# The band mask of four attention heads: added by a TensorE product into the scores' PSUM bank instead of by VectorE on the way to SBUF

## The chip, the cores and the metric

The kernel runs on one core of a Trainium2 chip. The metric is the device time of one execution in microseconds; the profile gives beside it the span from the first to the last recorded instruction. A core has five engines with queues of their own: TensorE (PE, its weight loads listed as PEld), VectorE (DVE), ScalarE (ACT), GpSimd (POOL) and SyncE (SP), which here issues DMA transfers. Matrix products are written into PSUM, eight banks of 128 partitions by 512 fp32 numbers; the other operands lie in SBUF. The engines wait for each other through semaphores.

## The reference, cut to what matters

Two networks of two layers each run one behind the other on 256 tokens of width 1024. The second has, in each layer, a projection, two convolutions, eight attention heads in two kinds of four, an output projection and a mixture of 16 experts. The change touches the first kind, attention in a window of 128 positions around each query, joined with attention to 256 context tokens and a sink logit:

```
s_loc = jnp.einsum('bnqkgd,bnjkd->bnkgqj', qb, kw).astype(jnp.float32) * scale
s_ctx = jnp.einsum('bnqkgd,bckd->bnkgqc', qb, kc).astype(jnp.float32) * scale
...
valid = (kpos >= 0) & (kpos < s) & (jnp.abs(qpos - kpos) <= WINDOW)
s_loc = jnp.where(valid[None, :, None, None], s_loc, -jnp.inf)
...
p = jax.nn.softmax(jnp.concatenate([s_loc, s_ctx, sl], axis=-1), axis=-1)
```

The second kind of heads sees all 512 keys without a mask. With 256 tokens the window cuts off only two corners of a head's 256 by 256 local scores.

## The kernel before

Every engine has its program written out by hand, in one function per engine; the order of the work is the order of the code. Waits and signals are put between them by helpers: `open_bank` (the function inside the TensorE program) makes TensorE wait until a bank's last user has given it free (`bank_free`), `bank_full` tells the readers that a bank is filled, `after` waits for a named event.

A head is a "unit", a dictionary made by `unit` (line 506). For the second network `block2_units` (line 537) makes four masked heads (numbers 0 to 3, those with `bias`) and four unmasked ones for the 256 tokens; in its first layer eight more follow for the context tokens. A head of the first eight has 512 keys: 256 local ones and 256 of the context. Its scores fill two banks, one for each tile of 128 queries; in a bank the local keys stand in columns 0 to 255 and the context keys in 256 to 511. Heads alternate between banks 4, 5 and banks 2, 3.

A head goes through these steps:

- `scores` (TensorE, line 815): two fp32 products into each of two banks (line 824). In the profile an fp32 product is two records.
- `maxima` (VectorE, line 2377): the largest score of each query. A masked head first adds the mask while it moves the scores to SBUF (line 2389 for the local keys, line 2391 for the rest, which is scaled only), gives the bank free, and takes the maximum from SBUF (line 2394). An unmasked head takes it from the bank itself. Lines 2399 to 2402 scale the maximum where that is still to do, compare it with the sink and negate it.
- `exps` (ScalarE, line 1803): the exponential with its sum (line 1817) and that of the sink (line 1823). A masked head's comes from SBUF; an unmasked head's from the bank, which ScalarE then gives free.
- `normalise` (VectorE, line 2405): the probabilities (line 2412).
- `turn` (TensorE, line 828): eight transposes of the probabilities (line 836), evicted by ScalarE (line 1766).
- `values` (TensorE, line 840): the product with the values (line 847), evicted by VectorE (`output`, line 2429).

TensorE's `attend` (line 851) takes for each i the scores of head i+2, the turn of head i, the values of head i-1. In the second network the scores of heads 0 and 1 stand ahead of that, then the projections ac0 and ac1 (line 1188, 16 records each), then transposes for a convolution (line 1286); ah0 and ah1, the last two chunks of the same projection, stand behind the turn of head 0 and the values of head 0. ah0 takes the bank that ScalarE gives free after the Silu of line 2203. GpSimd's short convolution (lines 1700 to 1705) starts when ah1 is evicted (line 2192), and the later heads' outputs are held back until it is through.

The mask `winmask` is a constant in SBUF, 128 partitions by two tiles of 256 numbers, 0 inside the window and -1e30 outside. `ident` is the 128x128 identity that the transposes use.

Of the kernel before, what the change touches and what calls it, by code (L numbers as in the profile page):

```python
# [219 lines left out]
def build(nc, w, out, table, stop=None):  # L220
# [5 lines left out]
    unit_at, n = {}, 0  # L226
# [18 lines left out]
    with ExitStack() as ctx:  # L245
        def sb(name, shape):
            return ctx.enter_context(nc.sbuf_tensor(name, shape, F32))
# [15 lines left out]
        sink = sb("sink", [P, DEPTH, N_HEADS])  # L263
# [18 lines left out]
        def con(name):  # L282
            at, n = CONSTS[name]
            return const[:, at:at + n]
# [12 lines left out]
        ident = con("ident")  # L297
# [92 lines left out]
        def ctx_hat(t):  # L390

            return xT[:, 4 * (t - 2):4 * (t - 2) + 4, 0:SEQ]
# [110 lines left out]
        block = ctx.enter_context(nc.Block())  # L503


        def unit(stage, i, q, k, scale, v, y, keys=256, bias=None, sink_at=None, size=512, parts=None):

            return dict(deep=4 if size == 1024 and i not in (2, 3) else 2, key=(stage, i), n=i, q=q, k=k, scale=scale, v=v, y=y, keys=keys, bias=bias, sink=sink_at, size=size, parts=parts)

        def half(t, c, j, n0=0, n=SEQ):  # L510
            return t[64 * j:64 * j + 64, c, n0:n0 + n]

        na_units = [unit("na", h, [half(b_qkT, h // 2, h % 2)], [[half(b_qkT, 4 + h // 2, h % 2)]], 64 ** -0.5,
                         [b_v[:, kb, 64 * h:64 * h + 64] for kb in range(2)],
                         [(y1T[64 * (h % 2):64 * (h % 2) + 64, 4 + h // 2, :], 64 * (h % 2))],
                         bias=nab[:, :, h, :], parts=[tuple(v[64 * (h % 2):64 * (h % 2) + 64, 4 + h // 2] for v in (x_hi, y1_lo))]) for h in range(B_HEADS)]
# [8 lines left out]
        def probsT_of(u):  # L525

            return area(2048 + u["n"] % 2 * u["size"], u["keys"] // P, 256)

        ml_units = [unit("ml", h, None, None, P ** -0.5, [a_v[:, kb, P * h:P * h + P] for kb in range(2)],
                         [(y1T[:, h, :], 0)], parts=[(x_hi[:, h], y1_lo[:, h])]) for h in range(A_HEADS)]  # L530
        diff_units = [unit("diff", h, None, None, 64 ** -0.5, [v_rows[:, kb, P * h:P * h + P] for kb in range(2)],
                           [(y1T[:, h, :], 0)]) for h in range(C_HEADS)]

# [3 lines left out]
        def block2_units(layer):  # L537
            us = []
            for s in range(2 if layer == 0 else 1):
                for kind in range(2):  # L540
                    for h in range(N_HEADS):
                        kv = h // 2
                        tok = [0, SEQ] if s == 0 else [SEQ]
                        us.append(unit(f"mix{layer}", len(us), [half(qk, 4 * kind + h % 2, kv, SEQ * s)],
                                       [[half(qk, 4 * kind + 2, kv, t)] for t in tok], HD ** -0.5,
                                       [v2[:, t // P + i, kind, 64 * kv:64 * kv + 64] for t in tok for i in range(2)],
                                       [(y_hi[64 * (h % 2):64 * (h % 2) + 64, 2 * kind + h // 2, SEQ * s:SEQ * s + SEQ], 64 * (h % 2))],
                                       keys=256 * len(tok), size=1024, bias=con("winmask").rearrange("p (t k) -> p t k", t=2)
                                       if (kind, s) == (0, 0) else None, sink_at=sink[:, layer, h:h + 1] if kind == 0 else None))
            return us  # L550

# [19 lines left out]
        def _(pe):  # L571
            def open_bank(key, b):
                fills[key] = (b, filled[b] + 1)
                if filled[b]:
                    pe.wait_ge(bank_free[b], filled[b])
                filled[b] += 1
                return bank[b]
# [3 lines left out]
            def dense_bank(key):  # L581
                dense[0] += 1
                return open_bank(key, dense[0] % 4)
# [37 lines left out]
            def passes(dst, w_parts, x_parts, first, last):  # L621

                (w_hi, w_lo), (v_hi, v_lo) = w_parts, x_parts
                pe.matmul(dst, w_hi, v_hi, start=first, stop=False)  # L624
                pe.matmul(dst, w_lo, v_hi, start=False, stop=False)  # L625
                return pe.matmul(dst, w_hi, v_lo, start=False, stop=last)  # L626
# [182 lines left out]
            def x_parts(c):  # L809
                return x_hi[:, c], x_lo[:, c]  # L810
# [4 lines left out]
            def scores(u):  # L815
                parts = 1 if u["keys"] == 256 else 2
                for part in range(parts):
                    b = open_bank(("s",) + u["key"] + (part,), 4 + u["n"] % 2 if parts == 1 else (4, 2)[u["n"] % 2] + part)
                    for t in (range(2) if parts == 1 else [part]):
                        for kb in range(len(u["k"])):  # L820
                            at = 256 * (t if parts == 1 else kb)
                            nk = len(u["k"][kb])
                            for c in range(nk):
                                mm = pe.matmul(b[:, at:at + 256], u["q"][c][:, t * P:t * P + P], u["k"][kb][c],  # L824
                                               start=(c == 0), stop=(c == nk - 1))
                    mm.then_inc(bank_full[fills[("s",) + u["key"] + (part,)][0]], 1)

            def turn(u):
# [50 lines left out]
            for kind in range(2):  # L879
                g = dense_bank(("gates", kind))  # L880
                for d in range(2):
                    for c in range(KC):
                        at = slice(8 * kind + 4 * d, 8 * kind + 4 * d + 4)
                        mm = passes(g[0:4, 256 * d:256 * d + 256], (gate_w_hi[:, c, at], gate_w_lo[:, c, at]), x_parts(c),
                                    c == 0, c == KC - 1)
# [5 lines left out]
            for kind in range(2):  # L891
                for d in range(2):
                    for t in range(2):
                        at = 4 * (4 * kind + 2 * d + t)
                        mm = pe.transpose(g[:, at:at + 4], g_max[:, 2 * kind + d, t * P:t * P + P], ident[0:4, 0:4])
# [91 lines left out]
            for layer in range(DEPTH):  # L987
                if layer == 1:
# [9 lines left out]
                    for b in range(4):  # L998
                        project_T(("odd_in", b), x_parts)
                        for j in range(2):  # L1000
                            i = 2 * b + j
# [95 lines left out]
                if layer == DEPTH - 1:  # L1097
# [3 lines left out]
                    for j in range(4):  # L1101
                        b = open_bank(("hc", j), 4 + j)
                        for c in (2 * j, 2 * j + 1):
                            for t in (2, 3):
                                at = 256 * (c % 2) + P * (t - 2)
                                mm = pe.transpose(b[:, at:at + P], ctx_hat(t)[:, c // 2, P * (c % 2):P * (c % 2) + P], ident)
# [9 lines left out]
            for layer in range(DEPTH):  # L1116
# [121 lines left out]
                for blk, n0, n1 in IN2_BLOCKS:  # L1238
                    wb = wb0 if (layer, blk) == (0, "b") else w_block(("in2", layer, blk))
                    if blk in "dc":  # L1240
# [11 lines left out]
                        if blk == "d":  # L1252
                            gate_rows_of(0)
                            pe.wait_ge(*after("spread", layer))
                            b = dense_bank(("refold", layer))
                            for j in range(2):
                                for s in range(seqs):
                                    at = KC * (2 * j + s)
                                    mm = pe.matmul(b[:, at:at + KC], spread[:, 2 * j + s].rearrange("p c r -> p (c r)"), col8[:, :], start=True, stop=True)
                            for s in range(seqs):  # L1260
                                at = 4 * KC + NE * s
                                mm = pe.matmul(b[:, at:at + NE], con("ones"), shifted[:, s, 0, :], start=True, stop=True)
                            mm.then_inc(*filled_now(("refold", layer)))
                    elif blk == "ab":
                        chunk("ab0", wb, 0)
                        rotations(("ck0", "dq0", "dq1"))
                        turn_conv()
                        rotations(("dk0",))
                        chunk("ab1", wb, P)
                        us = block2_units(layer)  # L1270
                        pe.wait_ge(*after("rope_out", ("qk", layer, "dk0")))
                        for u in us[:2]:
                            scores(u)
                        chunk("ac0", wb, 2 * P)
                        chunk("ac1", wb, 3 * P)
                    elif blk == "b" and layer:
                        for name, at in CHUNKS.items():
                            if n0 <= at < n1:
                                chunk(name, wb, at - n0)
# [3 lines left out]
                for c in range(2):  # L1283
                    b = open_bank(("ub", layer, c), (7, 0)[c])
                    for t in tiles:
                        mm = pe.transpose(b[:, P * t:P * t + P], u_rows[:, t, P * c:P * c + P], ident)
# [40 lines left out]
                for nb in range(2):  # L1327
                    wb = w_block(("out2", layer, nb))
                    for t in tiles:
                        b = dense_bank(("out2", layer, nb, "out", t))  # L1330
                        for c in range(KC):
                            src = y_lo[:, c] if c < 2 else yb[:, c - 2] if c < 4 else y_hi[:, c - 4]
                            mm = pe.matmul(b[:, :], src[:, t * P:t * P + P], wb(c), start=(c == 0), stop=(c == KC - 1))  # L1333
# [3 lines left out]
                        k = nb * n_half + t  # L1337
# [10 lines left out]
                b = dense_bank(("affT", layer))  # L1348
                for t in range(T2):
                    mm = pe.transpose(b[0:R, P * t:P * t + P], aff[:, t].rearrange("p s e -> p (s e)")[:, 0:R], ident)  # L1350
# [4 lines left out]
                b = dense_bank(("posT", layer))  # L1355
                for t in range(T2):
                    mm = pe.transpose(b[:, 64 * t:64 * t + R], picked[0:R, P * t:P * t + P], ident[0:R, 0:R])
# [1775 lines left out]
```

## Time and profile before

| what | us |
|---|---|
| median of three runs | 2422.75 |
| the three runs | 2411.51, 2422.75, 2423.61 |
| the profiled execution | 2422.05 |
| its span | 2420.2 |
| TensorE busy | 2194.9 (91% of the span) |
| VectorE busy | 752.2 (31%) |
| ScalarE busy | 634.4 (26%) |
| GpSimd busy | 739.4 (31%) |

The shares of busy time are an average over stages with different limits. In the chain of work that ended last TensorE holds 65% of the span, DMA 20%, VectorE 7% and ScalarE and GpSimd 3% each. The masked heads are met twice, in the second network's two layers, so what they cost has to be read there: from the chain in order of time, from what each engine waited for, and from the granted clock in short stretches (1.00 is TensorE's full clock of 2.4 GHz, 0.50 the lower level of 1.2 GHz).

### The profile page before, as it was taken

To read this page: it belongs to the slowest core of one execution; us is meant where nothing else is said; L and a number is where in the kernel's file an instruction comes from. 1 tells how busy PE (TensorE), PEld (TensorE's weight loads), DVE (VectorE), ACT (ScalarE), POOL (GpSimd) and SP (SyncE) were. 2 spreads that over 40 slices of the span, in tenths; PEclk is the share of its full clock that TensorE was granted. 3 is DMA by queue.
4 is the path that set the end of the run, shared out by engine and by line. 5 is a ranking of instruction groups with operands and counts; after the bars stand their busy time and mean duration, and the time that the engine had idled before them with its cause. 6 is when DMAs were issued, how large, how long until landed. Compare 5 with 4: busy or idle time off the path is not lost.

```text
span 2420.2 us, 32871 instructions
## 1 busy us (share of the span) xinstructions
PE 2194.9 (91%) x13382; PEld 1354.8 (56%) x13382; DVE 752.2 (31%) x1440; ACT 634.4 (26%) x925; POOL 739.4 (31%) x624
## 2 busy tenths in 40 slices
PE   7998999999799999999999999999889996888886
PEld 7876789878687898865543333333257642222221
DVE  4864220122622212377523222222147420010101
ACT  3544333434544334212512000010022420000001
POOL 7665367897283777710300000000000200000000
PEclk9999999999899999999999999999999998999997
DMA  9433759755157697441215899999962369999997
GB/s 299 140 118 126 261 199 317 244 179 178 36 182 254 208 324 241 143 177 39 86 53 209 341 427 429 429 429 428 424 232 78 134 277 423 427 428 429 429 428 307
DMA packets 151381, 635.98 MB, mean 263 GB/s; under 512 B 7816, under 2 KB 14216, under 8 KB 120920
## 3 DMA queue, kind: packets, MB, share of 16 engines
q1 hardware_dynamic: 148224, 623.78, 66.4%
q0 software_dynamic: 2608, 9.25, 1.3%
q8 instruction: 86, 1.41, 0.2%
q10 hardware_dynamic: 424, 1.22, 0.2%
q14 instruction: 39, 0.32, 0.0%
HBM read 633.17 MB, written 1.05 MB: 262 GB/s over the span
## 4 chain that ended last, share of the span: by engine, by line
PE 65%; DMA 20%; DVE 7%; ACT 3%; POOL 3%; issue 2%; SPq 1%; DVEq 0%; ACTq 0%; POOLq 0%
PE bank L1375 14%; PE bank L624 9%; PE bank L626 9%; PE bank L625 9%; DMA ring<-in_w_gate 9%; DMA ring<-in_w_up 8%; PE bank L1188 4%; PE bank L1333 3%; DMA ring<-in_w_down 3%; PE bank L847 2%; PE bank L1197 2%; PE bank L970 2%; POOL ring_r L1639 2%; PE bank L824 1%; PE bank L1205 1%
## 5 line engine op out<-in xcount | busy, mean ns | idle before, releaser
L1375 PE MATMUL bank<-ring,arena 128*32 128x512 f32 x4424 | 657.4, 630 | 120.6 <-DMA ring<-in_w_gate 53.9
L1639 POOL TENSOR_TENSOR ring_r<-ring,ring_r 128x512 fp32r<-128x512 f32 (+1 forms) x468 | 575.2, 1274 | 294.4 <-ACT ring_r L1734 265.6
L1375 PEld LDWEIGHTS bank<-ring,arena 128*32 128x32 f32 x4424 | 192.7, 115 | 560.3 <-issue 536.6
L624 PE MATMUL bank<-ring_r 128*128 128x256 f32 (+1 forms) x1504 | 463.4, 308 | 14.2 <-POOL ring_r L1639 8.6
L626 PE MATMUL bank<-xT_r,ring_r 128*128 128x256 f32 x1248 | 354.9, 284 | 0.0
L625 PE MATMUL bank<-ring_r 128*128 128x256 f32 x1104 | 312.9, 283 | 0.0
L624 PEld LDWEIGHTS bank<-ring_r 128*128 128x128 f32 x1504 | 289.8, 193 | 37.4 <-issue 18.0
L1734 ACT ACTIVATE ring_r<-ring 128x2048 fp32r<-128x2048 f32 (+1 forms) x119 | 216.7, 1827 | 289.2 <-DMA ring<-in_ffn_w_gu 141.2
L626 PEld LDWEIGHTS bank<-xT_r,ring_r 128*128 128x128 f32 x1248 | 240.1, 192 | 0.0
L625 PEld LDWEIGHTS bank<-ring_r 128*128 128x128 f32 x1104 | 211.6, 192 | 0.7 <-issue 0.5
L1668 POOL TENSOR_TENSOR arena<-const 128x1024 f32<-128x1024 f32 x6 | 12.0, 2003 | 594.8 <-DVEq L2288 525.5
L1766 ACT ACTIVATE arena<-bank 128x512 f32<-128x512 f32 (+1 forms) x144 | 83.7, 581 | 260.6 <-PE bank L836 71.9
L2256 ACT ACTIVATE arena<-bank 128x512 f32<-128x512 f32 x24 | 13.0, 594 | 489.2 <-PE bank L1375 489.2
L2969 DVE TENSOR_TENSOR x<-x,bank 128x512 f32<-128x512 f32 x80 | 52.2, 683 | 212.5 <-PE bank L1452 212.2
L1188 PE MATMUL bank<-xT,ring 128*128 128x512 f32 (+1 forms) x320 | 112.4, 509 | 3.9 <-ACTq L2204 1.9
L1639 POOL TENSOR_TENSOR spare_r<-spare,ring_r 128x512 fp32r<-128x512 f32 x76 | 100.6, 1364 | 11.9 <-ACT ring_r L1734 7.2
L1188 PEld LDWEIGHTS bank<-xT,ring 128*128 128x128 f32 x320 | 64.1, 203 | 47.8 <-issue 38.6
L2944 DVE TENSOR_TENSOR arena<-bank,arena 128x512 f32<-128x512 f32 x24 | 15.4, 685 | 234.1 <-PE bank L1375 234.1
L626 PE MATMUL bank<-ring_r 128*128 128x512 f32 x208 | 84.5, 406 | 0.0
L624 PE MATMUL bank<-ring_r,arena_r 128*128 128x512 f32 (+1 forms) x208 | 79.2, 381 | 2.2 <-POOL ring_r L1639 1.8
L1700 POOL TENSOR_TENSOR arena<-arena 128x512 f32<-128x512 f32 (+1 forms) x4 | 3.8, 952 | 246.4 <-ACTq L1772 246.2
L625 PE MATMUL bank<-ring_r,arena_r 128*128 128x512 f32 (+1 forms) x208 | 78.5, 378 | 0.0
(356 smaller groups left out, 2720.3 us busy)
## 6 DMA issues: line engine op xcount, KB each, us to landing
ring<-in_w_gate SPq DMA_DIRECT2D x52, 2048.0 KB, 17.2
ring<-in_w_up SPq DMA_DIRECT2D x52, 2048.0 KB, 17.3
ring<-in_w_down SPq DMA_DIRECT2D x40, 2048.0 KB, 18.1
ring<-in_ada_w SPq DMA_DIRECT2D x41, 1024.0 KB, 7.5
ring<-in_w_down SPq DMA_DIRECT2D x41, 1024.0 KB, 18.2
ring<-in_ffn_w_gu SPq DMA_DIRECT2D x35, 1024.0 KB, 5.6
ring<-in_w_up SPq DMA_DIRECT2D x18, 1024.0 KB, 8.7
ring<-in_w_gate SPq DMA_DIRECT2D x17, 1024.0 KB, 5.0
```

The source lines that it names most:

```text
L624: pe.matmul(dst, w_hi, v_hi, start=first, stop=False)
L625: pe.matmul(dst, w_lo, v_hi, start=False, stop=False)
L626: return pe.matmul(dst, w_hi, v_lo, start=False, stop=last)
L847: mm = pe.matmul(b[p0:p0 + dv, 256 * i:256 * i + 256], u["v"][kb][:, i * dv:(i + 1) * dv], probsT_of(u)[:, kb, :], start=(kb == 0), stop=( ...
L970: mm = pe.matmul(b[32 * j:32 * j + 32, :], scT[:, UK * h + k, :], ws[j][:, k], start=(h == 0 and k == 0), stop=(h == 1 and k == UK - 1))
L1188: mm = pe.matmul(b[:, 0:n], wb(c)[:, at:at + P], xT[:, c, 0:n], start=(c == 0), stop=(c == KC - 1))
L1333: mm = pe.matmul(b[:, :], src[:, t * P:t * P + P], wb(c), start=(c == 0), stop=(c == KC - 1))
L1375: mm = pe.matmul(dst[nb][CAP * b:CAP * b + CAP, :], src[:, c, CAP * b:CAP * b + CAP], rooms[b % G], start=bi_first, stop=bi_last)
L1639: pool.tensor_tensor(lo[:, c], whole[:, c], hi_of(u)[:, c, 0:n], ALU.subtract).then_inc(*signal("w_lo", (u, c)))
L1734: act.activation(hi_of(u)[:, 0:kc, 0:n_col], room_of(slot)[:, 0:kc, 0:n_col], ACT.Copy).then_inc(*signal("w_hi", u))
L1766: link(act.activation(dst, src, func))
L2969: dve.tensor_tensor(xs, xs, bank[bank_at][:, :], ALU.add).then_inc(m["sum_free"], 1)
```

## The change

The masked heads carry their mask as `mask` and no longer as `bias`. `scores` adds one product per bank: the identity as weights, the mask's 256 columns for that tile of queries as the moving operand, accumulated onto the local scores. With no `bias` a masked head then takes the unmasked heads' branches in `maxima` and `exps`, whose code is not touched: the maximum is read from the bank, the scale is applied to the maximum (one small instruction more, since these heads have a sink) and inside the exponential, and ScalarE gives the bank free. The mask is added ahead of the scaling by 1/8 and not behind it; -1e30 is far below any score either way.

```
-        def unit(stage, i, q, k, scale, v, y, keys=256, bias=None, sink_at=None, size=512, parts=None):
+        def unit(stage, i, q, k, scale, v, y, keys=256, bias=None, sink_at=None, size=512, parts=None, mask=None):
...
-                                       keys=256 * len(tok), size=1024, bias=con("winmask").rearrange("p (t k) -> p t k", t=2)
+                                       keys=256 * len(tok), size=1024, mask=con("winmask").rearrange("p (t k) -> p t k", t=2)
                                        if (kind, s) == (0, 0) else None, sink_at=sink[:, layer, h:h + 1] if kind == 0 else None))
...
                             for c in range(nk):
+                                masked = u["mask"] is not None and kb == 0
                                 mm = pe.matmul(b[:, at:at + 256], u["q"][c][:, t * P:t * P + P], u["k"][kb][c],
-                                               start=(c == 0), stop=(c == nk - 1))
+                                               start=(c == 0), stop=(c == nk - 1 and not masked))
+                            if masked:
+                                mm = pe.matmul(b[:, at:at + 256], ident, u["mask"][:, t, :], start=False, stop=True)
                     mm.then_inc(bank_full[fills[("s",) + u["key"] + (part,)][0]], 1)
```

On TensorE, at the scores of heads 0 and 1 in the second network's first layer, stood before:

```order
L824 MATMUL bank4<-arena 128x256 [waits bank_free4,rope_out]
L824 MATMUL bank4<-arena 128x256
L824 MATMUL bank5<-arena 128x256 [waits bank_free5]
L824 MATMUL bank5<-arena 128x256
L824 MATMUL bank2<-arena 128x256 [waits bank_free2]
L824 MATMUL bank2<-arena 128x256
L824 MATMUL bank3<-arena 128x256 [waits bank_free3]
L824 MATMUL bank3<-arena 128x256
```

and now, where line 825 is the score product of line 824 and line 828 the mask's:

```order
L825 MATMUL bank4<-arena 128x256 [waits bank_free4,rope_out]
L828 MATMUL bank4<-const 128x256
L825 MATMUL bank4<-arena 128x256
L825 MATMUL bank5<-arena 128x256 [waits bank_free5]
L828 MATMUL bank5<-const 128x256
L825 MATMUL bank5<-arena 128x256
L825 MATMUL bank2<-arena 128x256 [waits bank_free2]
L828 MATMUL bank2<-const 128x256
L825 MATMUL bank2<-arena 128x256
L825 MATMUL bank3<-arena 128x256 [waits bank_free3]
L828 MATMUL bank3<-const 128x256
L825 MATMUL bank3<-arena 128x256
```

One product per bank is new, 16 in the kernel; the waits are the same.

On VectorE, at the maxima of head 3 in the first layer (line 2401 is the comparison with the sink, 2402 the negation), stood before:

```order
L2389 SCALAR_TENSOR_TENSOR arena<-bank2,const 128x256 [waits bank_full2,bank_full1]
L2391 TENSOR_SCALAR arena<-bank2 128x256 [waits dve_step]
L2394 TENSOR_REDUCE small<-arena 128x1 [waits dve_step]
L2389 SCALAR_TENSOR_TENSOR arena<-bank3,const 128x256 [waits bank_full3,dve_step]
L2391 TENSOR_SCALAR arena<-bank3 128x256 [waits dve_step]
L2394 TENSOR_REDUCE small<-arena 128x1 [waits dve_step]
L2401 TENSOR_SCALAR small<-small,sink 128x2 [waits dve_step]
L2402 TENSOR_SCALAR small<-small 128x2 [waits dve_step]
```

and now, three lines further down in the file:

```order
L2397 TENSOR_REDUCE small<-bank2 128x1 [waits bank_full2,bank_full1]
L2397 TENSOR_REDUCE small<-bank3 128x1 [waits bank_full3,dve_step]
L2402 TENSOR_SCALAR small<-small 128x2 [waits dve_step]
L2404 TENSOR_SCALAR small<-small,sink 128x2 [waits dve_step]
L2405 TENSOR_SCALAR small<-small 128x2 [waits dve_step]
```

Eight instructions are now five; the wait for the turn of head 1 (`bank_full1`) has stayed.

On ScalarE, at the exponentials of heads 2 and 3 in the first layer, with the table load that stands ahead of them, stood before:

```order
L1817 ACT_TABLE_LOAD [waits act_step,bank_full1]
L1817 ACTIVATE arena,small<-arena,small 128x512 [waits nmax]
L1817 ACTIVATE arena,small<-arena,small 128x512 [waits act_step]
...
L1817 ACTIVATE arena,small<-arena,small 128x512 [waits act_step,bank_full1,nmax]
L1817 ACTIVATE arena,small<-arena,small 128x512 [waits act_step]
```

and now:

```order
L1820 ACT_TABLE_LOAD [waits act_step,bank_full4,bank_full1]
L1820 ACTIVATE arena,small<-bank4,small 128x512 [waits nmax]
L1820 ACTIVATE arena,small<-bank5,small 128x512 [waits act_step,bank_full5]
...
L1820 ACTIVATE arena,small<-bank2,small 128x512 [waits act_step,bank_full2,bank_full1,nmax]
L1820 ACTIVATE arena,small<-bank3,small 128x512 [waits act_step,bank_full3]
```

The source is a bank, and the scores' own semaphores are waited for as well.

## Rows read from the trace of the kernel before

**Rows 1.** Busy tenths of the DMA engines in the page's 40 slices.

```profile
DMA  9433759755157697441215899999962369999997
```

**Rows 2.** VectorE's line of the mask addition: count, ns min/median/max, first and last start.

```profile
L2389 DVE SCALAR_TENSOR_TENSOR arena<-bank,const x16: 423/424/425, 1134.6 to 1888.4; 128x256 f32<-128x256 f32 x16
```

**Rows 3.** Timeline, VectorE, head 3, first layer: start, us, instruction [idle before <-releaser].

```profile
1162.49 0.42 DVE L2389 SCALAR_TENSOR_TENSOR arena<-bank,const 128x256 f32<-128x256 f32 x1 [4.91 <-PE bank L836]
...
1163.52 0.69 DVE L2394 TENSOR_REDUCE small<-arena 128x1 f32<-128x512 f32 x1
1164.24 0.42 DVE L2389 SCALAR_TENSOR_TENSOR arena<-bank,const 128x256 f32<-128x256 f32 x1
```

**Rows 4.** Timeline, VectorE, unmasked heads of the same layer.

```profile
1187.01 0.69 DVE L2394 TENSOR_REDUCE small<-bank 128x1 f32<-128x512 f32 x1 [0.71 <-PE bank L824]
1187.87 0.69 DVE L2394 TENSOR_REDUCE small<-bank 128x1 f32<-128x512 f32 x1 [0.17 <-PE bank L824]
...
1194.95 0.17 DVE L2399 TENSOR_SCALAR small<-small 128x2 f32<-128x2 f32 x1
```

**Rows 5.** Chain that ended last, first layer: start, us, engine and line.

```profile
1130.79 3.65 PE bank L824 x16
...
1152.38 7.13 PE bank L1188 x16
1159.51 1.92 PE bank L824 x8
...
1164.33 7.08 PE bank L1188 x16
...
1172.22 1.19 POOL arena L1700
...
1193.44 0.03 POOLq L1706
```

**Rows 6.** The same chain, the rotation products (128x128 weights, 256 columns, fp32).

```profile
1121.33 1.29 PE bank L1223 x6
```

**Rows 7.** Line of the rotation products: one record's ns min/median/max.

```profile
L1223 PE MATMUL bank<-arena,const x24: 379/379/796, 1113.4 to 1855.5; 128*128 128x256 f32 x24
```

**Rows 8.** Timeline, first layer: head 0's second exponential, head 2's scores, ah0.

```profile
1139.49 0.72 ACT L1817 ACTIVATE arena<-arena,small 128x512 f32<-128x512 f32 x1
...
1149.18 1.99 PE L824 MATMUL bank<-arena 64*128 64x256 f32 x8
...
1152.38 7.13 PE L1188 MATMUL bank<-xT,ring 128*128 128x512 f32 x16 [0.19 <-ACTq L2204]
```

**Rows 9.** Chain that ended last, second layer.

```profile
1872.47 0.82 ACT arena L1817 x2
...
1875.20 0.39 ACT arena L1766
...
1878.53 5.15 PE bank L1188 x16
...
1888.49 3.65 PE bank L1188 x16
```

**Rows 10.** Timeline, TensorE, second layer, from the end of ac1 to ah0.

```profile
1872.64 0.60 PE L1286 MATMUL bank<-const,arena 128*128 128x128 f32 x4
...
1875.78 1.06 PE L836 MATMUL bank<-const,arena 128*128 128x128 f32 x8 [0.61 <-ACTq L1767]
1878.53 5.15 PE L1188 MATMUL bank<-xT,ring 128*128 128x256 f32 x16 [1.69 <-ACTq L2204]
```

**Rows 11.** Stretches: length, busy PE, PEld, DVE, ACT, POOL (instructions), clock, DMA, GB/s.

```profile
1149.00:1153.00 4.00, 3.81 (x21) 2.67 (x20) 0.73 (x2) 3.38 (x5) 0.00 (x0) 1.00 0.89 326
...
1878.50:1880.00 1.50, 1.47 (x4) 1.20 (x5) 1.28 (x4) 1.19 (x2) 0.00 (x0) 0.50 0.64 257
1880.00:1882.00 2.00, 2.00 (x7) 1.66 (x6) 1.71 (x7) 1.83 (x2) 0.00 (x0) 0.64 0.00 0
1882.00:1884.00 2.00, 2.00 (x10) 1.50 (x9) 0.25 (x1) 1.73 (x7) 0.00 (x0) 1.00 0.00 0
```

More of the change, by code:

```diff
@@ L503, in build @@
         block = ctx.enter_context(nc.Block())
-        def unit(stage, i, q, k, scale, v, y, keys=256, bias=None, sink_at=None, size=512, parts=None):
-            return dict(deep=4 if size == 1024 and i not in (2, 3) else 2, key=(stage, i), n=i, q=q, k=k, scale=scale, v=v, y=y, keys=keys, bias=bias, sink=sink_at, size=size, parts=parts)
+        def unit(stage, i, q, k, scale, v, y, keys=256, bias=None, sink_at=None, size=512, parts=None, mask=None):
+            return dict(deep=4 if size == 1024 and i not in (2, 3) else 2, key=(stage, i), n=i, q=q, k=k, scale=scale, v=v, y=y, keys=keys, bias=bias, sink=sink_at, size=size, parts=parts, mask=mask)
         def half(t, c, j, n0=0, n=SEQ):
```

## The prediction

> **What bounds the kernel now.** I read the 40 slices first, to see where the changed code lies and whether the DMA engines or the compute engines set the pace there. The masked heads are met in two short stretches, one per layer of the second block, at about 1130 to 1170 us and 1862 to 1893 us. The row of VectorE's mask addition says so: 16 of them, 0.424 us each, the first at 1134.6, the last at 1888.4 [rows 2]. The DMA digits of these stretches are low (1, 2, 1 in slices 18 to 20 and 2, 3 in slices 30 and 31, counted from 0, of 60.5 us each) [rows 1]: the weight ring is full and waits for compute. The expert phases behind them run with the digits at 9. So a delay or gain that reaches the end of either attention stage should reach the end of the kernel undiminished: the transfers behind it are as many as before and begin that much later or earlier.
>
> Then I read the chain that ended last, in both stretches, because an average over the kernel says nothing about 30 us.
>
> In the first layer the chain is TensorE: the scores of heads 0 and 1 at 1130.79, the projections after them, ah0 at 1152.38, the scores of head 3 at 1159.51, ah1 at 1164.33. From ah1 it passes to GpSimd's short convolution (1172.22), which holds it until 1193.44 [rows 5]. No mask addition is on it. VectorE is even idle for 4.91 us before head 3's addition [rows 3].
>
> In the second layer the chain shows VectorE's mask addition and maxima of heads 0 and 1, then ScalarE's exponentials of head 1 (1872.47), an eviction (1875.20), a table load and two Silus, then TensorE's ah0 at 1878.53 and from there TensorE again, to the end of the heads [rows 9]. TensorE waits there 0.61 us before turning head 0 and 1.69 us before ah0 [rows 10].
>
> **The change part by part.** *Removed from VectorE.* Per bank an addition, a scaling and a maximum over SBUF, 1.75 us from one bank's start to the next [rows 3], become one maximum read from PSUM, 0.86 us from start to start, as the unmasked heads have it [rows 4]. Each head gains one small scaling of 0.17 us [rows 4]. That is 2 x 0.89 - 0.17 = 1.61 us per head, 12.9 us for the eight. In the first layer all of it lies beside TensorE's chain and is worth nothing. In the second it counts only as far as TensorE's 2.30 us of waiting.
>
> *Added to TensorE.* 16 products of the identity (128x128) with 256 mask columns in fp32. The nearest row is the rotation product, the same shape and type: six records, that is three products, take 1.29 us on the chain, 0.43 us each [rows 6]. From above: one record alone lasts 0.379 us [rows 7], so 0.76 us for two that don't overlap. From below: nothing, if the product went beside the half-height score products. I take 0.43 us, since the row is the same operation back to back. Per head 0.86 us, per layer 3.44 us.
>
> *Moved to ScalarE.* The exponentials read PSUM instead of SBUF, and ScalarE now gives the scores' bank free, after the exponential, where VectorE gave it after the addition. Whether an exponential from PSUM takes longer matters only in the second layer, where two of them stand ahead of ah0; the 1.1 us worked out below cover it. The bank: head 2's scores at 1149.18 need head 0's bank, whose second exponential starts at 1139.49 and lasts 0.72 us [rows 8]. That is 9 us to spare, and heads 3 to 5 have several us each. Cost nothing.
>
> *First layer, sum.* Heads 0 and 1 stand on the chain: 4 banks x 0.43 = 1.72. Head 2's 0.86 fills the 0.19 us that TensorE waits for ScalarE before ah0 [rows 8], 0.67 is left (ScalarE's own work there starts from TensorE's ac1 and moves with it). Head 3's 0.86 is whole. Together +3.25 us at ah1, and GpSimd's convolution and all behind it start that much later.
>
> *Second layer, sum.* Between 1872.64, where ac1 is through, and ah0, TensorE waits 0.61 + 1.69 = 2.30 us [rows 10]. The masks of heads 0 and 1 arrive ahead of that (1.72) and head 2's inside it (0.86), 2.58 us in all: TensorE has no wait left and comes to ah0 0.28 us later, at 1878.81. Is ScalarE through by then? Its eviction of ac1 can begin at 1872.64 + 1.72 = 1874.36 and needs the same 1878.53 - 1875.20 = 3.33 us to free the bank [rows 9]: 1877.7, 1.1 us before TensorE. For that head 1's exponentials must start 0.95 us earlier than 1872.47. VectorE is 2 x 1.61 = 3.2 us shorter and gets its scores at most 1.72 us later, so 1.5 us earlier is there.
>
> Then the clock. ah0 took 5.15 us, while ah1, the same 16 products, took 3.65 [rows 9]: behind the two waits the granted clock was 0.50 and 0.64, the lower level of 1.2 GHz, and back at 1.00 from 1882 [rows 11]. In the first layer the same sequence with 0.19 us of waiting kept 1.00 [rows 8, 11]. With its waits filled, the second layer should keep it too: -1.50 us. Head 3's masks add 0.86. Together 0.28 - 1.50 + 0.86 = -0.36 us.
>
> The Trainium skill has a rule on each side of this. Its page "TensorE: Matmul & The Clock Gate", Part 1, says that the throttled clock is the default and that a busy array releases it; by that rule the filled waits keep the clock and the sum is +2.9, and the trace agrees (full clock in the first layer, half behind 2.30 us of waits). Part 4 of the same page says that transposes do not count as busy in the same way; two sets of them stand around head 2's scores, so by that rule the clock could fall all the same and the sum would be +4.4. The first layer, with the same transposes at 1.00, speaks against it.
>
> **Total.** 3.25 - 0.36 = +2.9 us on the profiled execution's 2422.05 (span 2420.2): 2424.9. The median of the three runs is 2422.75, 0.7 us above the profiled one, so that is +0.1%. The 12 us between the three runs, and 0.5% of the time, are as large: nothing under 0.5% can be told from no change.
>
> **The rivals.** *The clock falls all the same in the second layer.* Then ah0 stays at 5.15 us and the sum is 3.25 + 0.28 + 0.86 = +4.4, 2426.4. For it: TensorE still passes two sets of transposes there. Against: no wait is left. At 0.76 us a product on top, 8 x 0.76 - 0.19 and 8 x 0.76 - 2.30 add to +9.7: 2431.7, the upper end of the range.
>
> *The products cost nothing and VectorE's relief is all that shows.* First layer 0, second layer all of the waits and the clock, -2.30 - 1.50 = -3.8: 2418.2. For it: score products use 64 of the 128 rows. Against: the chain counts 1.92 us for eight records of them [rows 5], 0.24 each, so they leave no room beside them.
>
> *Slower: the bank's release.* ScalarE frees a bank only after the exponential, so TensorE, whose queue holds the next scores ahead of the turn that VectorE's normalisation feeds, could stand at the scores of head 2 or 3 long enough to lose its clock; the 16 products of ah0 and ah1, 7.13 and 7.08 us in the first layer [rows 5], would double. That is +14.2, with the masks +17.5: 2439.5, 0.7% slower. It decides only if an exponential ends after the scores two heads on are due; the margin is 9 us at head 2.
>
> *The run falls with the lowest of the three.* They span 2411.51 to 2423.61 with no cause that the profile shows; +2.9 on the lowest is 2414.4.
>
> **How the numbers follow.** Forecast 60% (its own range 2422 to 2427), clock falls or dearer product 20%, products free 8%, bank release 4%, low run 8%. The range of 2412 to 2432 takes in all but the bank release and the ends of the others. Faster by over 0.5% (below 2410.6) needs a run under the lowest seen: 3%. Slower by over 0.5% (above 2434.9) is the bank release and a little more: 5%. The rest, 92%, is within 0.5%.
>
> **What would show it.** In the new trace: 32 records of the mask product at about 0.215 us apart; the additions of rows 2 gone and VectorE's busy time some 13 us lower; in the first layer ah0 and ah1 starting 2.4 and 3.3 us later against the scores of head 0, and GpSimd still on the chain; in the second no wait before ah0, the clock at 1.00, ah0 in 3.65 us. The forecast is wrong if ah1 in the first layer is not later, if TensorE waits at the scores of head 2 or 3, or if the DMA-bound phase behind takes up the delay.

## The result: 0.5% slower, by twice the price forecast for the added products

| | median, us | runs | ratio to before |
|---|---|---|---|
| before | 2422.41 | 12, 2411.51 to 2427.75 | |
| after | 2431.59 | 12, 2425.79 to 2444.44 | 1.0048, 95% interval 1.0031 to 1.0065 |

In microseconds the ratio is +11.6, between +7.5 and +15.7; the forecast was +2.9. The profiled execution took 2429.87 us. VectorE is busy for 741.6 us there, 10.6 less than before, TensorE for 2197.8, 2.9 more, and the page's totals tell no more than that.

The chain that ended last, first layer, after (start, us, engine and line; line 825 is the score product, 828 the mask's, 1191 the projection), which answers to [rows 5]:

```profile
1128.32 0.63 PE bank L825 x2
1128.94 0.63 PE bank L828 x2
1129.57 1.06 PE bank L825 x4
1130.63 0.63 PE bank L828 x2
...
1154.65 6.87 PE bank L1191 x16
...
1167.98 7.08 PE bank L1191 x16
1175.08 0.61 ACT arena L2195
1175.87 1.19 POOL arena L1703
```

The chain is still TensorE up to ah1 and then GpSimd, as forecast. But a mask product (two records) takes 0.63 us of the chain, not 0.43, and the score products behind it show the same excess: four records in 1.06 us, where 4 x 0.215 are 0.86. Heads 0 and 1 take 1135.26 - 1128.32 = 6.94 us, where they took 3.65. That is +3.29, 0.82 for each of four banks.

TensorE's weight loads, first layer, after (start, us, load, [idle before it]; the first is of the projection):

```profile
1127.30 0.19 PEld L1191 LDWEIGHTS bank<-xT,ring 128*128 128x128 f32 x1 [0.24 <-issue]
1128.24 0.29 PEld L825 LDWEIGHTS bank<-arena 64*128 64x128 f32 x2 [0.76 <-issue]
1128.87 0.30 PEld L828 LDWEIGHTS bank<-const 128*128 128x128 f32 x2 [0.33 <-issue]
1129.50 0.73 PEld L825 LDWEIGHTS bank<-arena 64*128 64x128 f32 x4 [0.33 <-issue]
```

Within the projection a 0.19 us load is followed by 0.24 us of idleness, together the 0.43 us of one 512-column record (16 of them take 6.87 us): the next weights are loaded while the record before runs. Where the shape changes, from 64 rows of weights (64\*128) to 128 (128\*128) or back, the load is late: at least 0.33 us of idleness, and it starts only together with its own product (the timeline lists that of line 828 at 1128.87 too). Each score product uses 64 rows and each mask product 128, so every bank now has two such changes. At 0.20 us each they are the 0.40 us that the sum lacked.

The chain, second layer, after, which answers to [rows 9]:

```profile
1865.91 0.63 PE bank L825 x2
...
1872.85 7.10 PE bank L1191 x32
1879.95 0.44 PE bank L1289 x4
...
1883.96 1.02 PE bank L839 x8
1884.98 3.46 PE bank L1191 x16
...
1894.90 3.65 PE bank L1191 x16
```

No wait and no VectorE or ScalarE is left between the scores and the heads; ah0, 5.15 us before, takes 3.46. The stretches of the second layer (length; busy PE, PEld, DVE, ACT, POOL; clock; DMA share; GB/s) answer to [rows 11]:

```profile
1878.50:1882.00 3.50, 3.50 (x17) 2.44 (x16) 0.00 (x0) 2.69 (x7) 0.00 (x0) 1.00 0.28 47
1882.00:1886.00 4.00, 4.00 (x22) 2.85 (x21) 0.95 (x2) 2.22 (x4) 0.00 (x0) 1.00 1.01 424
1886.00:1890.00 4.00, 4.00 (x18) 2.74 (x17) 2.21 (x8) 3.43 (x7) 0.00 (x0) 1.00 0.14 59
```

TensorE is busy throughout at a granted clock of 1.00, the 2.4 GHz level, where it stood at 0.50 before. VectorE's timeline at head 2 of that layer shows its relief and its emptiness, two maxima read straight from the banks behind 9.26 us without work:

```profile
1885.02 1.42 DVE L2397 TENSOR_REDUCE small<-bank 128x1 f32<-128x512 f32 x2 [9.26 <-PE bank L839]
```

**The measure for the experiments.** Single executions reach these stages some microseconds earlier or later for reasons of their own, so each kernel is measured by two stretches of its one profiled execution: from the first score (or mask) product of head 0 to the output projection's first product, in each layer, as the timeline lists their starts. Where an expectation below says 58.37 or 54.60 us, it counts the second layer from the chain's start, 0.09 or 0.07 us later.

| kernel | first layer | second layer | sum against before |
|---|---|---|---|
| before | 1223.46 - 1130.72 = 92.74 | 1920.44 - 1861.98 = 58.46 | |
| after | 1227.32 - 1128.25 = 99.07 | 1926.85 - 1865.84 = 61.01 | +8.9 |

The two stretches carry +8.9 us of the whole difference, inside its interval.

### The profile page after: what moved, and what is told of

The parts are those of the page before. It is cut to its first block, busy times and chain, and to the rows that moved or that the text cites. A ratio compares the mean times of both kernels' runs of the same rounds, so it can differ in the third digit from the quotient of the medians.

```text
span 2428.1 us, 32915 instructions
## 1 busy us (share of the span) xinstructions
PE 2197.8 (91%) x13414; PEld 1352.9 (56%) x13414; DVE 741.6 (31%) x1416; ACT 633.4 (26%) x925; POOL 739.4 (30%) x624
## 4 chain that ended last, share of the span: by engine, by line
PE 63%; DMA 21%; DVE 7%; POOL 4%; ACT 3%; issue 2%; SPq 1%; DVEq 0%; ACTq 0%; POOLq 0%
PE bank L1378 14%; DMA ring<-in_w_up 9%; PE bank L624 8%; PE bank L626 8%; PE bank L625 8%; DMA ring<-in_w_gate 8%; PE bank L1191 4%; PE bank L1336 3%; DMA ring<-in_w_down 3%; POOL ring_r L1642 3%; PE bank L850 2%; PE bank L825 2%; PE bank L1200 2%; PE bank L973 2%; DVE arena L2500 1%
```

## The experiments

The theory was that a mask product costs its own 0.43 us and two changes of shape, 0.20 us each. Against it stood that the added VectorE and ScalarE work from PSUM costs time, and that accumulating onto a bank just written does. A third rival, that any change of operands costs, is answered by the kernel before. Its chain in the first layer, with [rows 6] just ahead of the first line:

```profile
1122.62 0.87 PE bank L1234 x8
1123.49 0.43 PE bank L1223 x2
1123.93 6.87 PE bank L1188 x16
...
1161.43 1.02 PE bank L836 x8
1162.46 1.87 PE bank L847 x8
```

Transposes (line 1234), rotations and projections, all with 128x128 weights, follow each other there at 0.11 us for a record of 128 columns, 0.215 for 256 and 0.43 for 512: other operands and other banks add nothing. Eight such transposes behind 64-row scores (line 836) take 1.02 us, 0.15 more. The values behind them, with 128 rows but only 64 columns of weights, take 1.87 us, where eight records of 256 columns are 1.72. So changes of shape had a price in the kernel before, and a change in the columns has one too.

**Products alone, relief alone.** The first kernel keeps the products and gives VectorE its addition back; the second has neither product nor addition and keeps the relief.

```
+                                       if (kind, s) == (0, 0) else None,
+                                       bias=con("winmask")... if (kind, s) == (0, 0) else None, sink_at=...
```

```
-                                       keys=256 * len(tok), size=1024, mask=con("winmask")...
+                                       keys=256 * len(tok), size=1024, mask=None, sink_at=...
```

> The mask products stay on TensorE and VectorE's addition comes back beside them (the mask is added twice, which changes no probability); banks are freed by VectorE as before. Stretches are counted from head 0's first score record to the first record of the output projection: 92.7 us (first layer) and 58.5 us (second) before, 99.1 and 61.0 after the change. Theory S (each change between 64-row score products and 128-row products stands exposed on TensorE with 0.20 us, so a mask product in the middle of a bank costs 0.43 + 2 x 0.20 = 0.83 us): first layer 99.1 as in the changed kernel; second layer about 61, because TensorE's longer stream fills its own waits and VectorE's relief is worth next to nothing; in all +9 us on before, ratio 1.004. Theory B (the product costs 0.43 us as forecast, the rest of the loss comes from ScalarE giving the banks free or from the maxima and exponentials read from PSUM): first layer 96.0, second layer about 59, in all +3 to +4 us.

> No mask at all: neither VectorE's addition nor TensorE's product (the window mask is left out of the output); maxima and exponentials read PSUM and ScalarE frees the banks, as in the changed kernel. Theory S: first layer 92.7 us as before, second layer 58.5 - 2.30 (TensorE's waits) - 1.50 (clock) = 54.7; in all -3.8 us, ratio 0.998. Theory B: the first layer is longer than before by several us, 95 to 96, since what costs is still there.

| kernel | first layer | second layer | sum against before | ratio to before |
|---|---|---|---|---|
| products alone | 98.87 | 61.01 | +8.7 | 1.0044 [1.0020, 1.0068] |
| relief alone | 92.94 | 54.67 | -3.6 | 0.9974 [0.9957, 0.9991] |

The products alone cost what the whole change costs, to 0.2 us. The relief alone costs nothing, and it gains in the second layer what was to be gained there. But beside the products it is worth nothing: the second layer takes 61.01 us with the products whether VectorE still adds or not. The chain of the second layer with the products alone (line 840 the transposes, 1192 ah0):

```profile
1884.21 1.03 PE bank L840 x8
1885.24 3.46 PE bank L1192 x16
```

and without the mask:

```profile
1874.77 1.92 PE bank L824 x8
1876.69 1.03 PE bank L838 x8
1877.71 3.70 PE bank L1190 x16
```

In both TensorE reaches ah0 without a wait and runs it at full speed. So either half of the change ended the waits and the clock's fall by itself, and reading PSUM from VectorE and ScalarE cost nothing.

**Mask products first.** For heads 0 and 1 all four mask products go ahead of the sixteen score records, in heads 2 and 3 two at a time.

```
+            def mask_first(u):
...
+                    pe.matmul(b[:, 0:256], ident, u["mask"][:, part, :], start=True, stop=False)
...
-                                               start=(c == 0), stop=(c == nk - 1 and not masked))
-                            if masked:
-                                mm = pe.matmul(b[:, at:at + 256], ident, u["mask"][:, t, :], start=False, stop=True)
+                                               start=(c == 0 and not (masked and kb == 0)), stop=(c == nk - 1))
```

> The changed kernel with another order on TensorE: the mask products of a head's two banks (of heads 0 and 1 together, four of them) come first and open the banks, then the score products in one piece, the local ones accumulated onto the mask. The number of changes between 64-row and 128-row products is that of the kernel before. Theory S: 0.43 us a product and nothing else: first layer 92.7 + 3.25 = 96.0, second 58.5 - 0.36 = 58.1; +2.9 us in all, ratio 1.001; mask records 0.215 us apart. Theory A (what costs is accumulating onto columns that were just written): the local scores still accumulate, so a bank still costs 0.6 to 0.8 us and the stretches stay near 99 and 61.

First layer 96.06, second 57.98, together +2.8 us; ratio 1.0019 [0.9995, 1.0043]. The chain at heads 0 and 1 of the second layer (line 820 the mask's product, 837 the scores'), and the weight loads at the same place in the first:

```profile
1868.15 1.73 PE bank L820 x8
1869.87 3.65 PE bank L837 x16
```

```profile
1133.34 1.49 PEld L820 LDWEIGHTS bank<-const 128*128 128x128 f32 x7 [0.24 <-issue]
1135.16 3.32 PEld L837 LDWEIGHTS bank<-arena 64*128 64x128 f32 x16 [0.33 <-issue]
```

The same eight records take 1.73 us, 0.43 a product. Only one load is late, that of the scores, where a change of shape stood before too. This is the price that the prediction had taken, and the stretches come out at +2.8 us, beside its +2.9.

**The product elsewhere.** The mask product goes into the bank's columns 256 to 511 and is then overwritten by the context's scores, so nothing is accumulated.

```
-                                mm = pe.matmul(b[:, at:at + 256], ident, u["mask"][:, t, :], start=False, stop=True)
+                                mm = pe.matmul(b[:, 256:512], ident, u["mask"][:, t, :], start=True, stop=True)
```

> The changed kernel, but the mask product is written to the context keys' columns, whose scores then overwrite it (the window mask is left out of the output); nothing accumulates, order and shapes on TensorE are those of the changed kernel. Theory S: pieces of 0.63 us for two records as in the changed kernel, first layer 99.1, second 61.0. Theory A: two records take 0.43 us, first layer 96.0, second 58.1.

First layer 99.07, second 61.01 (one execution, 2434.86 us): the stretches of the changed kernel, to 0.01 us. TensorE's timeline, first layer:

```profile
1135.90 0.70 PE L825 MATMUL bank<-arena 64*128 64x256 f32 x2
1136.52 0.70 PE L828 MATMUL bank<-const 128*128 128x256 f32 x2
1137.15 1.13 PE L825 MATMUL bank<-arena 64*128 64x256 f32 x4
```

From start to start 0.63 us again. Accumulation is not the cause.

**Sixteen columns.** The changed kernel with each mask product cut to 16 of its 256 columns.

```
-                                mm = pe.matmul(b[:, at:at + 256], ident, u["mask"][:, t, :], start=False, stop=True)
+                                mm = pe.matmul(b[:, at:at + 16], ident, u["mask"][:, t, 0:16], start=False, stop=True)
```

> The changed kernel with each mask product on 16 of its 256 columns, at the same place between the score products; the mask on the other 240 columns is left out. By the theory of shape changes the two changes stay and only the columns go: at about 0.40 + 0.03 to 0.06 us a bank, first layer's stretch 92.74 + 8 x 0.45 - 0.19 = 96.1 us, second 54.60 + 3.6 = 58.2 us. If the price went with the columns (0.83 x 16 / 256 = 0.05 us a bank): first 92.9, second 55.0.

The chain, first layer:

```profile
1134.45 0.63 PE bank L825 x2
1135.08 0.32 PE bank L828 x2
1135.40 1.06 PE bank L825 x4
1136.46 0.33 PE bank L828 x2
```

A bank costs 1136.46 - 1135.08 = 1.38 us, 0.52 more than its 0.86 us of scores, with a sixteenth of the columns. The four score records still take 1.06, 0.20 over their own time; the mask's 0.32 hold the other change and two short records, and which has how much of them the trace doesn't say. The first layer's stretch was 96.64 us (96.1 expected; 92.9 if the price went with the columns; one execution, 2429.63 us). The second layer's, 63.40, missed the expected 58.2, for another reason. TensorE's timeline and the stretches ahead of it:

```profile
1859.69 3.62 PE L1191 MATMUL bank<-xT,ring 128*128 128x256 f32 x16
1865.05 0.70 PE L825 MATMUL bank<-arena 64*128 64x256 f32 x2 [1.75 <-DVEq L2291]
```

```profile
1865.00:1867.00 2.00, 1.95 (x8) 1.26 (x8) 1.50 (x6) 0.32 (x2) 0.00 (x0) 1.00 0.00 0
1867.00:1869.00 2.00, 2.00 (x7) 1.16 (x6) 1.72 (x4) 1.16 (x1) 0.00 (x0) 0.70 0.00 0
1869.00:1871.00 2.00, 2.00 (x6) 1.67 (x6) 1.47 (x6) 0.48 (x1) 0.00 (x0) 0.50 0.03 8
```

The clock fell inside the stretch, where in the kernel after it had fallen ahead of it (the projection ahead of the scores took 6.13 us there and 3.62 here). The scores of heads 0 and 1 took 8.27 us here against 5.72 in the first layer, and the projections behind them 9.45 against 7.10. Without these 4.9 us the stretch is 58.5.

**Two ways out, and one layer alone.** Since two corners are masked, a mask product needs only 128 of the 256 columns. Put behind all the scores of heads 0 and 1, and in heads 2 and 3 ahead of the transposes, it stands next to 128-row work and adds no change of shape. The second kernel does the same with identity and mask copied once as fp32r; the third does that in the second layer only, and the first layer's masks as before.

```
+                    cols = slice(128, 256) if part == 0 else slice(0, 128)
+                    pe.matmul(bank_of(key)[:, cols], ident, u["mask"][:, part, cols], start=False, stop=True)\
+                      .then_inc(bank_full[fills[key][0]], 1)
...
+                            scores(u, False)
+                        for u in us[:2]:
+                            mask_last(u)
```

```
+            pool.tensor_copy(mask_r, con("winmask")[:, 128:384])
+            pool.tensor_copy(ident_r, ident).then_inc(*signal("mask_r", 0))
```

```
+                                       ... mask=mask_r.rearrange("p (t k) -> p t k", t=2) if (kind, s, layer) == (0, 0, 1) else None,
+                                       bias=con("winmask").rearrange("p (t k) -> p t k", t=2) if (kind, s, layer) == (0, 0, 0) else None, ...
```

> The mask's products stand behind all of a head's score products (heads 0 and 1 together: behind those of both), next to 128-row work that follows there anyway, and cover only the 128 columns of a bank that the mask touches; the computation is the whole one. If a product's price is its own time and two changes of product shape at 0.20 us (the theory so far): no change of shape is added, 8 products of 128 columns at 0.215 us a layer. First layer's stretch 92.74 + 8 x 0.215 - 0.19 = 94.3 us, second layer's 54.60 + 1.72 = 56.3 us; against the kernel before 94.3 - 92.74 + 56.3 - 58.37 = -0.5 us, ratio 0.9998. If instead the 0.40 us a bank that came on top hangs on the product itself, wherever it stands: first 97.3, second 59.3, +5.5 us, ratio 1.002.

> The same places and columns, but identity and mask are copied once by GpSimd as fp32r, so that a mask product is one record where an fp32 product is two. By the theory of shape changes: 8 products a layer at about 0.11 us (half of 0.215), first layer's stretch 92.74 + 0.9 - 0.19 = 93.4 us, second 54.60 + 0.9 = 55.5 us; together -2.2 us, ratio 0.999. If the 0.40 us hangs on the product itself: first 96.6, second 58.7, +4.2 us, ratio 1.002.

> The way of the fp32r products in the second layer alone; in the first layer VectorE adds the mask as in the kernel before, where its work lies beside TensorE's chain. By the theory of shape changes: first layer's stretch 92.7 us as before, second 55.5 us: -2.9 us, ratio 0.9988, the best of all that compute the whole. If VectorE's relief in the first layer were worth something after all, this would be slower than the variant with fp32r products in both layers.

| kernel | first layer | second layer | sum against before | ratio to before |
|---|---|---|---|---|
| 128 columns last | 1228.46 - 1134.10 = 94.36 | 1921.48 - 1864.85 = 56.63 | -0.2 | 0.9982 [0.9963, 1.0001] |
| the same in fp32r | 1231.07 - 1135.77 = 95.30 | 1924.96 - 1868.72 = 56.24 | +0.3 | 0.9993 [0.9972, 1.0014] |
| fp32r, second layer only | 1217.46 - 1124.73 = 92.73 | 1908.57 - 1852.33 = 56.24 | -2.2 | 0.9999 [0.9974, 1.0023] |

TensorE's timeline of the first of them, first layer: eight records of the mask (line 821) in one row.

```profile
1134.10 3.72 PE L834 MATMUL bank<-arena 64*128 64x256 f32 x16
1137.74 1.16 PE L821 MATMUL bank<-const 128*128 128x128 f32 x8
1138.74 1.45 PE L1201 MATMUL bank<-xT,ring 128*128 128x512 f32 x3
```

The scores are back at 3.64 us for heads 0 and 1. The four products take 1138.74 - 1137.74 = 1.00 us; eight records of 128 columns are 0.87, and the rest is the change of shape that stood ahead of the projection before. The 0.40 us hung on the place, not on the product. The first layers came out as expected but for the fp32r kernel's, which lies 1.9 us over: TensorE's products behind GpSimd's convolution ran on the lower clock there. The timeline of the fp32r kernel, its stretch, and the same two of the 128-column kernel:

```profile
1200.07 3.55 PE L862 MATMUL bank<-arena 128*64 128x256 f32 x8 [1.59 <-DVEq L2311]
```

```profile
1200.00:1203.00 3.00, 2.93 (x8) 1.58 (x8) 2.31 (x7) 1.21 (x5) 0.00 (x0) 0.53 0.00 0
```

```profile
1199.10 1.91 PE L860 MATMUL bank<-arena 128*64 128x256 f32 x8 [1.56 <-DVEq L2306]
```

```profile
1199.00:1202.00 3.00, 2.90 (x13) 1.69 (x13) 2.47 (x8) 1.19 (x5) 0.00 (x0) 1.00 0.00 0
```

3.55 against 1.91 us behind nearly the same wait; 1.6 of the 1.9 us are that.

The second layers missed by 0.3, 0.7 and 0.7 us. With the masks at the end head 0's banks are whole only after head 1's scores, VectorE and ScalarE start later, and ScalarE sets ah0 again. The timeline of the kernel with the second layer alone:

```profile
1856.34 1.42 DVE L2414 TENSOR_REDUCE small<-bank 128x1 f32<-128x512 f32 x2 [1.90 <-PE bank L823]
```

```profile
1867.84 3.72 PE L1203 MATMUL bank<-xT,ring 128*128 128x256 f32 x16 [0.61 <-ACTq L2224]
```

TensorE waits 0.61 us before ah0, which still took its full-clock 3.72. In the 128-column kernel hardly any wait is left there, and its 0.3 us stay open. All three kernels are faster than the changed kernel (their intervals against before don't meet its own). None of the three is told apart from the kernel before: the differences of -2.2 to +0.3 us in the stretches are smaller than the intervals. That the last of them is the best, as expected, its ratio does not show.

## Why the prediction was wrong

**The step that failed: "I take 0.43 us, since the row is the same operation back to back."** The operation was the same, the neighbours were not. The rotation products of [rows 6] stand among products of their own shape; the mask product stands between score products of 64 rows. Measured are 0.43 us and 2 x 0.20 a bank, 0.83 in all, above even the upper bound of 0.76. That bound was the length of two records alone and holds no change of shape either. The row that had it was read wrongly: of [rows 5] I took 1.92 us for eight score records as 0.24 each. With the sixteen in 3.65 it is 0.215 each and one fixed 0.20 (8 x 0.215 + 0.20 = 1.92; 16 x 0.215 + 0.21 = 3.65), the change that stood there before.

With that price alone the prediction's own sum becomes 8 x 0.83 - 0.19 = +6.5 in the first layer (measured +6.3) and 8 x 0.83 - 2.30 - 1.50 = +2.8 in the second (measured +2.6): +9.3 us, where the forecast had +2.9 and the stretches measured +8.9.

The Trainium skill has the rule that speaks against this change, and it was not weighed: the page "TensorEngine Tiling (Array Packing)", section "Key Properties", says that a change of the tiling mode, not just of the tile, drains TensorE. The trace agrees if the 64-row and the 128-row products are two such modes, with 0.20 us a change; the page gives no price.

**What held.** In the first layer all of VectorE's relief was worth nothing (relief alone: 92.94 against 92.74), head 2's masks and the others reached ah1, and GpSimd's convolution passed the delay on. In the second the 2.30 us of waits went and the clock stayed at 1.00; ah0 fell by 1.69 us where 1.50 was forecast. The prediction let ScalarE be through in time only because VectorE was relieved; at the dearer price TensorE comes later, and the products alone ended the waits without any relief. ScalarE's later release of the banks cost nothing: no wait of TensorE stands at the scores of heads 2 and 3. VectorE's busy time fell by 10.6 us, not 13: the masked heads' own lines lost 32 x 0.424 us and gained 8 x 0.17, 12.2 us in all, and the engine's other lines came out longer in that execution. The 12.9 went from start to start, and the 0.86 us of [rows 4] held a wait of 0.17 us for TensorE.

**The rivals.** That the clock falls all the same is refuted by the clock of 1.00. That the products are free is refuted by the products alone (+8.7), though relief alone gave the -3.6 that it named (-3.8). The bank's release did not show. The dearer product, the range's upper end at 2431.7, was nearest to the measured 2431.59, but that is luck: it stood for two records that don't overlap; the chance of 0.05 for slower by over 0.5% was low beside a ratio of 1.0048.

## What to carry to other kernels

Price an added product with its neighbours: where its weights have another shape than those around it, two changes of shape come on top and can be as dear as the product. Put such products together, next to work of their own shape, and see which engine then gets its operand later. And where one row gives a count and a time, take a second row with another count before dividing: the difference shows what is fixed.

## What the runs showed of the hardware

- A change between 64-row and 128-row products cost 0.20 us, both ways, at full clock, whether the bank was accumulated onto or overwritten; into transposes of 128 columns it was 0.15 (1.02 us for eight against 0.87), and from these to products with 64 columns of weights 0.15 as well (1.87 against 1.72). With mask products of 16 columns 0.52 us a bank were left of 0.83. That the weight load does not run ahead at a change is seen (0.33 us of idleness at each in the changed kernel's banks); why it does not is not.
- The clock after a wait is not set by the wait's length alone: behind 1.59 us without work the granted clock was 0.53 in one kernel, and behind 1.56 us it stayed at 1.00 in another.
